# The sample's k, v, q and g as one burst in four column groups of TensorE's array, and its two w_out halves in two

## The diff under test

In tile 2 the four bursts become one at n = 3. For each of the 8 steps over k it issues four matmuls, k, v, q and g, each with `tile_position=(0, 32 * g)`: the same 16 columns of `hT_s` are loaded into columns 0, 32, 64 and 96 of the array, and the results go to partitions 0, 32, 64 and 96, k and q in R0, v and g in R1. It waits for the sample's rows, for the eviction of RR, and, newly, for `s_retb`, the last `ret_b` of tile 1 (VectorE's). ScalarE copies q to `q_s` and v to `v_s` at n = 4, and g to `g_s` at n = 6 (q_s and g_s lie in `xr`, on partitions 0 to 15), followed by the tanh. VectorE rotates k at n = 5 and q at n = 9, the latter from SBUF; the product with g reads SBUF too. GpSimd's rows move from n = 3 to 6 and from n = 8 to 10. In tile 4 the 16 matmuls of w_out are issued as 8 pairs in two column groups, and ScalarE evicts them in two pieces.

```diff
--- before.py
+++ after.py
@@ -244,6 +244,7 @@
     ct_s = po[:, 0, 64:128].rearrange("p (j c) -> p j c", j=4)
     rs_b = po[:DEC, 0, 256:512].bitcast(BF16)
     hc_g = po[:DEC, 1, 0:512]
+    q_s, g_s = xr[:DEC, 1, 0:512], xr[:DEC, 1, 512:1024]
     st_rs = small[:DEC, 8:20]
     conv_t = xr[:, 3].rearrange("p (a c) -> p a c", a=2)
     rot_t = tmp[:, 0:1024].bitcast(BF16).rearrange("p (b a c) -> p b a c", b=2, a=2)
@@ -388,9 +389,9 @@
 
         ID = count("ident idf te mask")
         SD = count("rk rq gs pm S ah rb z c1 c2 c3 c4 c5 mix " + " ".join("h%d p%d a%d q%d r%d b%d o%d m%d" % ((g,) * 8) for g in range(4)))
-        SA = count("v th tr rs hc rt g0 g1 g2 g3 fT fc")
+        SA = count("q th tr rs hc rt g0 g1 g2 g3 fT fc")
         SO = count("rk kte rq rp")
-        SE = count("k v q g tr sc kv o E rt f dn ft co")
+        SE = count("k v q g tr sc kv o E rt f0 f dn ft co")
 
         def freed(t, n):
             kind, i = ORDER[t][n]
@@ -434,19 +435,15 @@
                 x.then_inc(s_trk, 1)
 
             def sample(t, n):
-                if t == ST and n in (1, 3, 6, 9):
-                    kind = {1: "k", 3: "v", 6: "q", 9: "g"}[n]
-                    if n == 1:
-                        e.wait_ge(d_hn[PRE_S % 2], turn_count(PRE_S))
-                        e.wait_ge(s_ev, fin_unit(t - 1, 2) + 1)
-                    elif n == 6:
-                        e.wait_ge(s_sdv, SD["rk"])
-                    elif n == 9:
-                        e.wait_ge(s_sact, SA["v"])
-                    out = R0 if n in (1, 6) else R1
+                if t == ST and n == 3:
+                    e.wait_ge(d_hn[PRE_S % 2], turn_count(PRE_S))
+                    e.wait_ge(s_ev, fin_unit(t - 1, 2) + 1)
+                    e.wait_ge(s_retb, 4 * t)
                     for k in range(8):
-                        x = e.matmul(out[:DEC, :], lhsT=hT_s[:, k, :], rhs=slab[:, SLAB[kind], k, :], start=(k == 0), stop=(k == 7))
-                    x.then_inc(s_spe, 1)
+                        for g, kind in enumerate(("k", "v", "q", "g")):
+                            x = e.matmul((R0, R1)[g % 2][32 * g:32 * g + DEC, :], lhsT=hT_s[:, k, :], rhs=slab[:, SLAB[kind], k, :], start=(k == 0), stop=(k == 7), tile_position=(0, 32 * g))
+                            if k == 7:
+                                x.then_inc(s_spe, 1)
                 if t == ST and n == 12:
                     e.wait_ge(s_spl, SO["kte"])
                     e.wait_ge(s_spl, SO["rq"])
@@ -489,11 +486,12 @@
                     e.wait_ge(s_sact, SA["rt"])
                     e.wait_ge(s_sdv, SD["mix"])
                     e.wait_ge(s_ev, fin_unit(t - 1, 2) + 1)
-                    for half in range(2):
-                        for k in range(8):
-                            x = e.matmul(RR[:DEC, half * 512:(half + 1) * 512], lhsT=(qT_s[:, k, :] if k < 4 else mix_s[:, k - 4, :]), rhs=slab[:, 7 + half, k, :],
-                                         start=(k == 0), stop=(k == 7))
-                    x.then_inc(s_spe, 1)
+                    for k in range(8):
+                        for half in range(2):
+                            x = e.matmul(RR[32 * half:32 * half + DEC, half * 512:(half + 1) * 512], lhsT=(qT_s[:, k, :] if k < 4 else mix_s[:, k - 4, :]), rhs=slab[:, 7 + half, k, :],
+                                         start=(k == 0), stop=(k == 7), tile_position=(0, 32 * half))
+                            if k == 7:
+                                x.then_inc(s_spe, 1)
 
             def extras(t, n):
                 sample(t, n)
@@ -752,15 +750,15 @@
                 return e.tensor_tensor(out=o[:, :, 1, :], in0=a[:, :, 1, :], in1=b[:, :, 1, :], op=ALU.add)
 
             def sample(t, n):
-                if t == ST and n in (2, 7):
-                    e.wait_ge(s_spe, SE["k"] if n == 2 else SE["q"])
-                    e.wait_ge(*stored(ST - 1, 2)) if n == 2 else e.wait_ge(s_spl, SO["rk"])
-                    rotate(R0[:DEC, :], DEC, rot_s[:DEC, 0], rs_1, rs_2, s_sdv)
+                if t == ST and n in (5, 9):
+                    e.wait_ge(s_sact, SA["q"])
+                    e.wait_ge(*stored(ST - 1, 2)) if n == 5 else e.wait_ge(s_spl, SO["rk"])
+                    rotate(R0[:DEC, :] if n == 5 else q_s, DEC, rot_s[:DEC, 0], rs_1, rs_2, s_sdv)
                 if t == ST and n == 11:
                     e.wait_ge(d_st, 16)
                     e.tensor_copy(out=S_bs, in_=S2[:, 1])
                     e.wait_ge(s_sact, SA["th"])
-                    e.scalar_tensor_tensor(out=gs_s, in0=hc_g, scalar=1.0, in1=R1[:DEC, :], op0=ALU.add, op1=ALU.mult).then_inc(s_sdv, 1)
+                    e.scalar_tensor_tensor(out=gs_s, in0=hc_g, scalar=1.0, in1=g_s, op0=ALU.add, op1=ALU.mult).then_inc(s_sdv, 1)
                 if t == ST + 1 and n == 2:
                     e.wait_ge(s_spe, SE["sc"])
                     e.tensor_tensor(out=Pm_s, in0=R0[:DEC, 0:H * DEC].rearrange("p (h c) -> p h c", h=H), in1=mask2s[:DEC], op=ALU.mult).then_inc(s_sdv, 1)
@@ -1098,12 +1096,13 @@
 
             def sample(t, n):
                 if t == ST and n == 4:
-                    e.wait_ge(s_spe, SE["v"])
-                    e.activation(out=v_s, in_=R1[:DEC, :], func=AF.Copy).then_inc(s_sact, 1)
-                if t == ST and n == 10:
                     e.wait_ge(s_spe, SE["g"])
+                    e.activation(out=q_s, in_=R0[64:64 + DEC, :], func=AF.Copy).then_inc(s_sact, 1)
+                    e.activation(out=v_s, in_=R1[32:32 + DEC, :], func=AF.Copy)
+                if t == ST and n == 6:
+                    e.activation(out=g_s, in_=R1[96:96 + DEC, :], func=AF.Copy)
                     e.wait_ge(*stored(ST - 1, 3))
-                    e.activation(out=hc_g, in_=R1[:DEC, :], func=AF.Tanh, scale=0.5).then_inc(s_sact, 1)
+                    e.activation(out=hc_g, in_=R1[96:96 + DEC, :], func=AF.Tanh, scale=0.5).then_inc(s_sact, 1)
                 if t == ST and n == 13:
                     e.wait_ge(s_spe, SE["tr"])
                     e.activation(out=kT_s, in_=R0b[:, 0:H * DEC].rearrange("p (h c) -> p h c", h=H), func=AF.Copy)
@@ -1123,7 +1122,11 @@
                     e.activation(out=qT_s, in_=R1b[:, 0:H * DEC].rearrange("p (h c) -> p h c", h=H), func=AF.Copy).then_inc(s_sact, 1)
                 if t == ST + 2 and n == 2:
                     e.wait_ge(s_spe, SE["f"])
-                    put_out(t, 4, DEC, RR)
+                    u = out_unit(t, 4)
+                    e.wait_ge(d_f[u % 2], 16 * (u // 2))
+                    for half in range(2):
+                        x = e.activation(out=po[:DEC, u % 2, half * 512:(half + 1) * 512], in_=RR[32 * half:32 * half + DEC, half * 512:(half + 1) * 512], func=AF.Copy)
+                    x.then_inc(s_ev, 1)
 
             def extras(t, n):
                 closing(closing1, t, n, 0)
@@ -1333,12 +1336,12 @@
                 return ap.rearrange("p (h d) -> p h d", h=H)
 
             def sample(t, n):
-                if t == ST and n == 3:
+                if t == ST and n == 6:
                     e.wait_ge(s_sdv, SD["rk"])
                     turn_rows(rs_1, rs_2, rs_k, DEC).then_inc(s_spl, 1)
                     e.wait_ge(s_spl, SO["rk"])
                     e.tensor_tensor(out=heads(kte_s), in0=heads(rs_k), in1=te_t[:DEC, 0, :].unsqueeze(2).broadcast_to([DEC, H, 128]), op=ALU.mult).then_inc(s_spl, 1)
-                if t == ST and n == 8:
+                if t == ST and n == 10:
                     e.wait_ge(s_sdv, SD["rq"])
                     turn_rows(rs_1, rs_2, rs_q, DEC).then_inc(s_spl, 1)
                 if t == ST + 1 and n == 7:
```

## The program it belongs to

```python
h   = rms_norm(x, pre_mix_w)
p   = h @ w_in                       # columns q, k, v, g | B, C, hc, each 512 wide
q   = rotary(q, pos);  k = rotary(k, pos) * RET_DK ** -0.5
o   = retention_chunkwise(q, k, v, s0)            # 4 heads of 128, decay per head
o   = rms_norm(o by head, ret_norm_w) * silu(g)
yc  = B * causal_dwconv(C * hc)
x   = x + rms_norm(concat[o, yc] @ w_out, post_mix_w)
f   = (gelu(causal_dwconv(h2 @ w_up)) * (h2 @ w_gate)) @ w_down     # h2 = rms_norm(x)
x   = x + rms_norm(f, post_ffn_w)
```

## Where the time went without the edit

| what | us |
|---|---|
| time, median of 3 runs (lowest to highest) | 1969.08 (1968.04 to 1970.44) |
| the profiled execution, slowest core | 1966.46 |
| its span, core 3 | 1964.9 |
| spans of the eight cores | 1954.2 to 1964.9 |
| TensorE busy | 1921.5 (98%) |
| VectorE, ScalarE, GpSimd busy | 1096.0, 827.8, 442.7 |
| tiles 2, 3 and 4 of the mixer (core 3) | from 172.4, 251.5 and 328.2 us |

### One profiled run, no edit

How to read it: one execution, slowest core, us unless ns; L and a number is a source line. 1 busy time by engine, 2 the same in 40 slices (tenths; PEclk the granted TensorE clock), 3 DMA queues, 4 the chain that set the end, 5 groups by cost and what they waited for, 6 DMA issues and landing times.

```text
span 1964.9 us, 34377 instructions; the slowest of 8 cores (1954.2 to 1964.9 us)
## 1 busy us (share of the span) xinstructions
PE 1921.5 (98%) x10334; PEld 947.2 (48%) x10334; DVE 1096.0 (56%) x2069; ACT 827.8 (42%) x1699; POOL 442.7 (23%) x877
## 2 busy tenths in 40 slices
PE   6899999999999999999999999999999999999998
PEld 3444444544444444444787544444444444444444
DVE  7664655755744761772575177247527716733542
ACT  4553544544544541551463055135316504622431
POOL 3343433533432210220121022012102201200100
PEclk9999999999999999999999999999999999999999
DMA  9777676776788961783474167347427715733521
GB/s 175 164 154 134 93 165 136 132 172 138 137 159 283 305 210 54 234 239 101 151 238 149 67 212 236 105 146 250 147 102 242 225 65 188 231 128 108 152 84 66
DMA packets 148455, 318.30 MB, mean 162 GB/s; under 512 B 72664, under 2 KB 74528, under 8 KB 148272
## 3 DMA queue, kind: packets, MB, share of 16 engines
q1 hardware_dynamic: 138896, 282.54, 47.3%
q0 software_dynamic: 9376, 33.56, 12.2%
HBM read 281.64 MB, written 77.34 MB: 183 GB/s over the span
## 4 chain that ended last, share of the span: by engine, by line
PE 92%; DMA 4%; DVE 1%; ACT 1%; issue 1%; POOL 0%; DVEq 0%; SPq 0%; ACTq 0%; POOLq 0%
PE GA L638 14%; PE RR L638 14%; PE GB L638 12%; PE GB L660 11%; PE RR L660 6%; PE GA L660 6%; PE GA L581 4%; PE GB L581 4%; PE GA L586 4%; PE GB L586 4%; DMA f_d<-po 2%; PE GB L599 2%; PE GA L599 2%; PE GA L635 1%; PE PX L635 1%; PE RR L635 1%
## 5 line engine op out<-in xcount | busy, mean ns | idle before, releaser
L1007 DVE SCALAR_TENSOR_TENSOR yc<-tmp,cvec,yc 128x512 f32<-128x512 f32 x256 | 192.3, 751 | 250.6 <-ACT yc L1257 249.8
L638 PE MATMUL GA<-hT,slab 128*128 128x512 bf16 x1232 | 280.3, 381 | 0.0
L638 PE MATMUL RR<-hT,slab 128*128 128x512 bf16 x1232 | 278.5, 379 | 0.0
L638 PE MATMUL GB<-hT,slab 128*128 128x512 bf16 x1120 | 253.2, 379 | 0.0
L1412 POOL COPY tmp<-halo_f 128x2 f32<-128x2 f32 x256 | 123.5, 483 | 471.4 <-DVE yc L1011 471.4
L638 PEld LDWEIGHTS GA<-hT,slab 128*128 128x128 bf16 x1232 | 121.0, 98 | 146.7 <-issue 2.5
L1011 DVE SCALAR_TENSOR_TENSOR yc<-tmp,cvec,yc 128x512 f32<-128x512 f32 x256 | 190.3, 743 | 0.8
L638 PEld LDWEIGHTS RR<-hT,slab 128*128 128x128 bf16 x1232 | 120.5, 98 | 145.4
L954 DVE TENSOR_SCALAR st_y<-st_y 128x1 f32<-128x1 f32 (+1 forms) x32 | 4.9, 154 | 331.2 <-ACT junk L1237 331.2
L638 PEld LDWEIGHTS GB<-hT,slab 128*128 128x128 bf16 x1120 | 109.7, 98 | 132.1
L1227 ACT ACTIVATE qrot<-yc 128x512 bf16<-128x512 f32 x256 | 161.5, 631 | 15.9 <-DVE yc L1011 15.9
(11 more groups left out here) (384 smaller groups left out, 3216.8 us busy)
## 6 DMA issues: line engine op xcount, KB each, us to landing
slab<-wug_d SPq DMA_DIRECT2D x256, 512.0 KB, 4.6
f_d<-po SPq DMA_DIRECT2D x32, 512.0 KB, 4.3
wug_d<-w_ug POOLq DMA_DIRECT2D x32, 512.0 KB, 7.0
xr<-xp SPq DMA_DIRECT2D x32, 512.0 KB, 6.9
x_d<-xr SPq DMA_DIRECT2D x32, 512.0 KB, 6.5
xr<-x_d SPq DMA_DIRECT2D x32, 512.0 KB, 4.2
yp<-xr SPq DMA_DIRECT2D x31, 512.0 KB, 2.6
xa<-xp SPq DMA_DIRECT2D x30, 512.0 KB, 5.6
```

Of the source, the lines that this page charges most:

```text
L638: x = e.matmul(pair[:, u * 512:(u + 1) * 512], lhsT=wugv[:, q % NWUG, u, k, :], rhs=hT[:, t % 2, k, 0:512], start=(k == 0), stop=(k == 7))
L1007: e.scalar_tensor_tensor(out=a, in0=up[:, 1:513], scalar=fwc(c, 1), in1=a, op0=ALU.mult, op1=ALU.add).then_inc(s_a1, 1)
```

## Forecast, written ahead of the run

TensorE, busy 98% of the span, bounds the kernel. On core 3, 5.4 + 1.55 + 0.4 - 1.0 = 6.3 us saved, 5.9 elsewhere, 6.1 taken: 1969.1 - 6.1 = 1963.0 us; 8-in-10 range 1960.0 to 1967.5.

## Measured

The edit hardly moved the run time (-0.25%).

The changed kernel takes 1964.68 us in the median of 11 runs, against 1969.08 us shown before. The ratio to the kernel before on the same chip is 0.9975, with a 95% interval of 0.9965 to 0.9986: 0.25% faster, some 5 us. The forecast was 1963.0.

A forecast was written before the change was run, and what follows sets the result against it.

The forecast's parts named there:

- The burst: Tile 2, sample projections: four bursts of 7.66 us become one of 2.29 with edges; 5.4 us saved (4.9 to 5.7).
- w_out: Tile 4, the sample's 16 matmuls as 8 pairs: 3.66 us become 2.1, 1.55 us saved (1.3 to 1.7).
- Head of tile 2: Some 0.65 us of waiting for GB replaces 1.1 us for RR: 0.4 us saved on core 3, nothing elsewhere.
- ScalarE at nothing, up to 0.5: Tile 2: added q and g copies leave kT's copy 0.1 us slack; cost nothing, 0.5 us if x loads late.
- VectorE and GpSimd, 1.0 us at kte 3: Tile 2 after k2: their queued work makes kte 3 late for TensorE; 1.0 us lost, between 0 and 2.5.
- The sum: Whole kernel: 6.3 us saved on core 3, 5.9 on the others, 6.1 taken, giving 1963.0 us.
- Nothing given back in the FFN: From 760 us on, TensorE's one wait is 0.5 us on its own results, so the FFN returns none of the saving.
- What the profile would show: Signs: burst starts within 2.1 us, w_out's within 1.9, k2 some 5 us earlier; wrong if kT's copy waits 1 us.
- C: Rival, burst and w_out: groups stream one after another, 0.6 us saved, 1.0 lost at kte 3; 1969.5 us, chance 0.08.
- D: Rival, burst and w_out: serial streams and loads no longer hidden; 4.8 us slower, 1973.9 us, chance 0.05.
- A: Rival, more saved: full overlap, no loss at kte 3, a clock dip gone; 9.1 us saved, 1960.0 us, chance 0.09.
- B: Rival, head of tile 2: VectorE and GpSimd lose 2.5 us, kT's copy 0.5; 1965.0 us, chance 0.10.

The follow-up runs named there:

- b2: The kernel before, unedited, measured in another execution; 1968.21 us, ratio 1.0009.
- a2: The changed kernel, unedited, measured in another execution; 1960.39 us, ratio 0.9980 to the kernel before.
- e6: e4 with ScalarE's copies of the sample's q and v moved from n = 4 to 6, behind kT's first copy; 1957.71 us, ratio 0.9963.
- e4: Changed kernel with GpSimd's sample k rows at n = 8, not 6, and TensorE's sample transposes at 13, not 12; 1958.32 us, ratio 0.9961.
- e8: Changed kernel with only GpSimd's sample k rows moved, to n = 8 and not 6 of tile 2; 1961.74 us, ratio 0.9961.

## Looking back

### Why the prediction was right or wrong, point by point

**What bounds the kernel**: right. TensorE's time went, and the time followed.

**The burst**: the mechanism right, the term too small. It was put at 2.1 us and 0.19 of edges, nearer to the lower bound; it measured that bound, 1.73, and the edges as taken. Saved are 5.74 us, not 5.4, the upper end of the range given (4.9 to 5.7). The 32 loads, 85 to 90 ns each as before, cost nothing in the open. The estimate of 2.2 us from the Trainium skill ("TensorE: Matmul & The Clock Gate", Part 3, Packing small matmuls) lay above too: here the trace shows four times the pace of one group, 32 matmuls in the time of 8.

**w_out**: the same, 1.74 us saved and not 1.55 (bounds 1.3 to 1.7). A wait of 0.2 to 1.3 us in front of it takes nothing from that, as it stands there in b2 as well.

**Head of tile 2**: not tested by itself. On core 3 before, the 1.1 us for RR stood; after, line 444 waits on no core, while k1 waits for GB on some (0.83 us on core 5 of a2).

**ScalarE at nothing, up to 0.5**: too low for some cores, though its row for a late load (2.0 us in the earlier trace rows) was the hint. With 0.1 us of slack, each late x load shows: kT 0 waits 1.76 us on core 4 after, 2.55 and 2.35 on cores 3 and 5 of a2. A wait of 1 us or more there was named as a sign of being wrong, and it stood on 3 of the 16 cores. e6 takes the two copies (1.2 us) out of that path, and no core waits there.

**VectorE and GpSimd, 1.0 us at kte 3**: the right place, 0.6 to 0.9 measured. The step that failed is the next sentence: the transposes of the sample's rows at n = 12, called "the same microsecond, not another", were another loss, of 1.6 to 1.8 us on all cores. The working has the rsqrt behind the k rows and the second hb behind the rsqrt, but carries this on to kte 3 alone: the rotation of the sample's q stands behind the same hb, which waits 1.71 us and then runs 0.66 us longer beside kte. So q's rows, put at 13.6 us after k2, release the transposes at 15.5 (core 1 after), and these were due at 13.1 (13.7 with kte's wait). And the clock dip behind it, 1.5 us on about half the cores, was thought of as a thing the change might take away, not bring.

**The sum**: 7.5 us saved, and given back in tile 2 0.7 (kte) + 1.8 (line 452) + 0.4 x 1.5 (the dip, on 6 of the 16 cores of both measurements) = 3.1, by which 4.4 us are left; the two measurements of the changed kernel say 3.7 and 4.7 by their medians, 4.9 and 3.9 by their ratios, and the forecast was 6.1. Two errors partly cancelled: the saving was put 0.5 us too small and the loss 2.1 us too small. That 1963.0 came within 2 us is in part luck of this kind.

**Nothing given back in the FFN**: the first profile seemed to refute it (0.3 to 2.5 us on all cores); b2 has such a wait without the change, up to 1.8 us. In the mean the FFN has 1349.9 us after and 1348.5 in a2, against 1348.2 before and 1349.1 in b2: no loss that can be told from one execution to the next.

**What the profile would show**: "k2 of tile 2 starts some 5 us earlier counted from k0" was wrong. Only two of the four bursts stood ahead of k2, and one still does, so it starts 1.9 us earlier (9.07 us behind k0 and not 10.99; 3.1 us against core 3 before, with its wait). The other 3.8 us are gained between k2 and n = 12. That is also why the transposes at n = 12 come so much closer to k2.

**Rivals**: C and D are out, by 1.83 us for the burst. D's rule, from the same page of the Trainium skill, "What overlaps and what doesn't", that a load overlaps a running matmul only where the row group differs, does not hold here: all groups share all rows. The loads stay hidden all the same, as 32 matmuls with a load each take 1.83 us. A had the full overlap right and the absence of a loss wrong; e4, in which the losses are gone, shows 6.8 us under the kernel before (1958.32 against 1965.08). B, 1965.0, was nearest in number, and its 2.5 us lost to VectorE and GpSimd is what was measured (0.7 + 1.8), though at two places and not at kte 3 alone; its copy of kT was late on some cores, and the saving it took was 0.5 us too small.

### What to carry to other kernels

Small-M matmuls with the same K belong in different column groups of one burst, and the queue must offer another group soon enough: runs of four overlapped fully here, runs of eight in part, and finer interleaving than four brought nothing more. When a stretch of TensorE's work shrinks, walk through what hangs on it in each engine's queue and not only the next wait: a block moved ahead of a short operation (here the rsqrt) delays all that waits for it, and one or two numbers of the order, worth nearly as much again as the change itself (e8 and e4: 0.9961, a2: 0.9980), repair it. A wait seen in one execution is checked by a second execution of both kernels before a cause is sought.
